# A fused three-branch attention block: the norm and transpose head merged into the first projections, and weight slots handed out as they come free

**Profiler page.** How to read it: one execution, slowest core, us unless ns; L and a number is a source line. 1 busy time by engine, 2 the same in 40 slices (tenths; PEclk the granted TensorE clock), 3 DMA queues, 4 the chain that set the end, 5 groups by cost and what they waited for, 6 DMA issues and landing times.

```text
span 1215.2 us, 19224 instructions; the slowest of 8 cores (1201.9 to 1215.2 us)
## 1 busy us (share of the span) xinstructions
PE 1031.1 (85%) x6256; PEld 501.5 (41%) x6256; DVE 660.1 (54%) x827; ACT 503.0 (41%) x755; POOL 379.1 (31%) x334
## 2 busy tenths in 40 slices
PE   2627999988888999998589998886789997999996
PEld 1512555544444544463134443232334443444442
DVE  2623455755866477766276766777652221222266
ACT  4511655432334644452255555454422221222275
POOL 0202333333445333455443111211133334333300
PEclk9867999998998999998799999898999998999999
DMA  9894121112005121210921010510160104700088
GB/s 226 175 120 115 18 31 23 19 19 35 1 1 71 18 35 20 36 32 23 126 42 30 4 19 1 70 19 1 18 87 1 18 1 42 98 1 1 8 288 277
DMA packets 66241, 65.85 MB, mean 54 GB/s; under 512 B 2656, under 2 KB 58976, under 8 KB 65888
## 3 DMA queue, kind: packets, MB, share of 16 engines
q0 software_dynamic: 55200, 30.41, 21.2%
q1 hardware_dynamic: 10944, 34.21, 8.9%
HBM read 86.63 MB, written 8.39 MB: 78 GB/s over the span
## 4 chain that ended last, share of the span: by engine, by line
PE 66%; DMA 11%; DVE 9%; issue 6%; ACT 3%; POOL 3%; SPq 1%; DVEq 0%; ACTq 0%; POOLq 0%
PE psall L506 32%; PE psall L370 20%; DMA ring<-w_in 4%; DMA xs<-x 3%; PE psall L818 3%; DVE t L964 3%; PE psall L871 3%; PE psall L1012 3%; PE psall L576 2%; DMA rp<-rpbg 1%; DVE pA L1001 1%; PE psall L988 1%; DMA out<-on 1%; POOL ring L99 1%; DVE tF L615 1%
## 5 line engine op out<-in xcount | busy, mean ns | idle before, releaser
L506 PE MATMUL psall<-hT,ring 128*128 128x512 bf16 x1536 | 393.8, 397 | 16.8 <-DMA ring<-w_in 15.2
L506 PEld LDWEIGHTS psall<-hT,ring 128*128 128x128 bf16 x1536 | 144.5, 101 | 209.2 <-issue 74.4
L370 PE MATMUL psall<-hT,ring 128*128 128x512 bf16 x768 | 184.2, 383 | 11.8 <-DMA ring<-w_in 7.3
L1136 DVE TENSOR_TENSOR tt<-psall,sg 128x512 f32<-128x512 f32 x96 | 66.2, 691 | 189.5 <-ACT sg L1125 186.1
L1125 ACT ACTIVATE sg<-psall,mb_sb 128x512 f32<-128x512 f32 x96 | 65.8, 688 | 185.2 <-PE psall L370 185.2
L580 POOL TENSOR_TENSOR qT<-t,t 128x512 bf16<-128x512 f32 x48 | 65.7, 1370 | 171.9 <-DVE t L578 163.6
L370 PEld LDWEIGHTS psall<-hT,ring 128*128 128x128 bf16 x768 | 75.4, 98 | 104.7 <-issue 15.9
L506 PE MATMUL psall<-ring,hT 128*128 128x256 bf16 x896 | 114.4, 278 | 3.6 <-ACT vA L526 3.6
L563 ACT ACTIVATE multi<-psall 128x512 bf16<-128x512 f32 x96 | 57.3, 597 | 144.0 <-PE psall L506 143.6
L568 DVE TENSOR_TENSOR t<-psall,multi 128x512 f32<-128x512 f32 x96 | 66.2, 690 | 85.3 <-ACT multi L563 56.0
L827 ACT ACTIVATE pA<-psall 128x896 bf16<-128x896 f32 (+1 forms) x80 | 77.9, 974 | 81.3 <-PE psall L818 77.1
(11 more groups left out here) (103 smaller groups left out, 1234.7 us busy)
## 6 DMA issues: line engine op xcount, KB each, us to landing
ring<-w_in POOLq DMA_DIRECT2D x44, 512.0 KB, 9.2
xs<-x SPq DMA_DIRECT2D x32, 512.0 KB, 5.3
out<-on SPq DMA_DIRECT2D x16, 512.0 KB, 3.6
rp<-rpbg SPq DMA_DIRECT2D x16, 224.0 KB, 2.5
ring<-w_mem POOLq DMA_DIRECT2D x4, 512.0 KB, 11.6
ring<-w_out POOLq DMA_DIRECT2D x4, 512.0 KB, 26.0
ring<-w_br POOLq DMA_DIRECT2D x3, 512.0 KB, 7.6
wbr<-w_br POOLq DMA_DIRECT2D x3, 512.0 KB, 10.7
```

What stands on the lines that cost most here:

```text
L370: m = pe.matmul(banks[bank_i][0:ncols, 0:n_], lhsT=wv[:, c, col0:col0 + ncols], rhs=r, start=(c == 0), stop=(c == nchunk - 1))
L506: m = pe.matmul(banks[bank][:, cols], lhsT=lhs_fn(c), rhs=rhs_fn(c), start=(c == 0), stop=(c == 7))
L1136: sch.op("dve", lambda e: e.tensor_tensor(out=tts[b][:, :], in0=banks[3 + b][:, :], in1=sgs[b][:, :], op=ALU.mult), reads=[bkey(3 + b), (" ...
```

**Old kernel.**

| what | value |
|---|---|
| time, median of 3 | 1215.34 us (1214.52 to 1216.82) |
| the profiled execution: its time, span of its slowest core (core 2) | 1216.84 us, 1215.2 us |
| spans of the 8 cores | 1201.9 to 1215.2 us |
| mean granted TensorE clock of the cores | 0.943 to 0.951 of full speed |
| busy of PE / DVE / ACT / POOL, share of the span | 85% / 54% / 41% / 31% |
| chain that ended last: PE, DMA, DVE, issue | 66%, 11%, 9%, 6% |
| first score matmul | 122.4 us after the start |

**Computes.**

```python
h = rmsnorm(x) * pre_norm
parts = split(h @ w_in)            # w_in: 1024 x 11264
# A: 3 groups (dilation 1, 4, 16) x 8 heads of 64: banded attention, |i-j| <= 64 positions in the
#    dilated sequence; rotary on the first 16 dims of q and k; groups summed by softmax denominators
# B: 8 heads of 64: neighbourhood attention on a 32 x 64 grid, with a relative bias
# C: 4 heads of 128: attention to (rmsnorm(mem) * mem_norm) @ w_mem_kv
y = sum(sigmoid(gate_logits[b] + bias[b]) * ((out[b] * silu(g[b])) @ w_branch[b]) for b in "ABC")
out = x + rmsnorm(y @ w_out) * post_norm
```

**Modification.**

- The x tiles go to eight buffers that are parts of the accumulators accn and accd (not yet in use), the squares to za, the normed tiles to the buffers of the probabilities, and the gain vectors to the second v buffer. The head's own buffers and its barrier are gone.
- Per round of a loop over 20 rounds, one tile is normed, the one before it is transposed, and up to three chunks of projections whose tiles were transposed at least a round before are emitted: v and q, k of the first pair, then q, k of the second. What is left of the second pair's goes into the first window.
- The projections read hT by tile, so that they wait for their tiles only.
- The rotary tables come as 16 rows each instead of 128, copied to two places of tables that are filled with 1 and 0 first.
- One weight load is issued at the start, the second and third when tiles 0 and 2 have landed, the others after tile 15. A load takes whichever slot of the ring came free first.
- A chunk's permute matmul and what follows (`late`) is placed after the second half of the next projection, no longer after its first half; the last three v chunks of a window go behind the projections. v, rotary and gate chunks hold their PSUM bank while they are half done. The gate chunks of a finished pair begin later in their window.

```diff
...
-    def inherit(self, new, old):
-        st = self.state.get(old)
-        if st:
-            self.state[new] = [st[0], dict(st[1])]
+    def inherit(self, new, *olds):
+        d = {}
+        for old in olds:
+            st = self.state.get(old)
+            if st:
+                for src, t in list(st[1].items()) + ([(st[0][3], st[0])] if st[0] else []):
+                    k = (t[0],)
+                    if k not in d or d[k][2] < t[2]:
+                        d[k] = t
+        self.state[new] = [None, d]
...
 class WQ:
-    def __init__(self, sch, ring, specs, first=2):
+    def __init__(self, sch, ring, specs, first):
         self.sch = sch
         self.ring = ring
         self.specs = specs
         self.issued = 0
-        self.released = set()
+        self.free = list(range(len(ring)))
+        self.slot = {}
         self.limit = first
-        self.extra = ()
         self.try_issue()
...
-    def unlimit(self, extra_reads=()):
-        self.limit = None
-        self.extra = tuple(extra_reads)
+    def allow(self, limit, after=()):
+        self.limit = limit
+        self.sch.deps("pool", list(after), [])
         self.try_issue()
-        self.extra = ()
+
+    def view(self, j):
+        src, nch = self.specs[j]
+        return self.ring[self.slot[j]][:, 0:nch * src.shape[1]].rearrange("p (c n) -> p c n", c=nch)
 
     def try_issue(self):
-        n = len(self.ring)
-        while self.issued < len(self.specs):
+        while self.issued < min(len(self.specs), self.limit) and self.free:
             j = self.issued
-            if self.limit is not None and j >= self.limit:
-                break
-            if j >= n and (j - n) not in self.released:
-                break
-            slot = j % n
+            s = self.slot[j] = self.free.pop(0)
             src, nch = self.specs[j]
-            ncols = src.shape[1]
-            dst = self.ring[slot][:, 0:nch * ncols].rearrange("p (c n) -> p c n", c=nch)
-            self.sch.dma("pool", out=dst, in_=src.rearrange("(c p) n -> p c n", p=128),
-                         reads=list(self.extra), writes=[("ring", slot)], semkey="ring%d" % slot)
+            self.sch.dma("pool", out=self.view(j), in_=src.rearrange("(c p) n -> p c n", p=128),
+                         writes=[("ring", s)], semkey="ring%d" % s)
             self.issued += 1
 
     def get(self, j):
         assert j < self.issued, (j, self.issued)
-        slot = j % len(self.ring)
-        src, nch = self.specs[j]
-        ncols = src.shape[1]
-        v = self.ring[slot][:, 0:nch * ncols].rearrange("p (c n) -> p c n", c=nch)
-        return v, ("ring", slot)
+        return self.view(j), ("ring", self.slot[j])
 
     def release(self, j):
-        self.released.add(j)
+        self.free.append(self.slot[j])
         self.try_issue()
 
...
-    wq = WQ(sch, ring, specs)
+    wq = WQ(sch, ring, specs, 1)
...
-        pipeline_n([p0_job(tt) for tt in range(18)], [2, 1, 1, 1])
-        sch.barrier()
...
-        sch.dma("sp", out=ropeC, in_=c_ropeC[:, :], writes=["ropeC"], semkey="const4")
-        sch.dma("sp", out=ropeS, in_=c_ropeS[:, :], writes=["ropeS"], semkey="const5")
+        for (t_, c_, k_, v_) in ((ropeC, c_ropeC, "ropeC", 1.0), (ropeS, c_ropeS, "ropeS", 0.0)):
+            sch.op("dve", lambda e: e.memset(t_, v_), writes=[(k_, 0), (k_, 1)])
         sch.dma("sp", out=perm[:, :], in_=c_perm[:, :], writes=["perm"], semkey="const6")
...
+        held = set()
+
+        def dbank(hold=False):
+            while True:
+                b = DENSE[ring_next("d", len(DENSE))]
+                if b not in held:
+                    break
+            if hold:
+                held.add(b)
+            return b
...
-                st["bx"] = dbank()
-                mm_group(st["bx"], lambda c: wv[:, c, jj * 128:jj * 128 + 128], lambda c: hT[:, c, sl], 0, 4, [wk])
+                st["bx"] = dbank(True)
+                mm_group(st["bx"], lambda c: wv[:, c, jj * 128:jj * 128 + 128], lambda c: hT[:, c, sl], 0, 4,
+                         [wk] + hkeys(4 * tb, 4))
 
             def c1():
                 wv, wk = wq.get(idx[wname])
                 bx = st["bx"]
+                held.discard(bx)
...
-        def interleave(jobs, extra, lag):
+        def interleave(jobs, extra, tail):
             out_ = []
-            pend = []
+            pend = None
             extra = list(extra)
+            nx = max(0, len(extra) - tail)
+            rest = extra[nx:]
+            extra = extra[:nx]
             for n, (ch, late) in enumerate(jobs):
                 out_.append(ch[0])
-                if len(pend) >= lag:
-                    p_ = pend.pop(0)
-                    out_[-1] = (lambda a=ch[0], b=p_: (a(), b()))
-                out_.append(ch[1])
-                pend.append(late)
-                goal = len(extra) * (len(jobs) - n - 1) // len(jobs)
+                out_.append(ch[1] if pend is None else (lambda a=ch[1], b=pend: (a(), b())))
+                pend = late
+                goal = nx * (len(jobs) - n - 1) // len(jobs)
                 while len(extra) > goal:
                     out_.append(extra.pop(0))
-            out_ += pend
+            if rest:
+                out_.append(lambda a=rest[0], b=pend: (a(), b()))
+                out_ += rest[1:]
+            else:
+                out_.append(pend)
             return out_
...
-        wq.release(idx["A00v"])
-        for f_ in interleave(qk_jobs(0), [], 1):
-            f_()
+        xss = [a_[:, i // 2, 1024 * (i % 2):1024 * (i % 2) + 1024] for a_ in (accn, accd) for i in range(4)]
+        sqs = [za[:, i, :].bitcast(F32) for i in range(4)]
+        hbs = [p_[:, :, :].rearrange("p a b -> p (a b)") for p_ in ps]
+        gvec = vAs[1][:, :, :].rearrange("p a b -> p (a b)").bitcast(F32)
+        gbc, gbm = gvec[:, 0:1024], gvec[:, 1024:2048]
+        NX = 8
+        stat = es_.enter_context(sb("stat", [128, 4, 3], F32))
...
+        def x_load(tt):
+            i = tt % NX
+            sch.dma("sp", out=xss[i], in_=x_src(tt), writes=[("xs", i)], semkey="xs%d" % i)
+
+        def x_norm(tt):
+            i, i3 = tt % NX, tt % 4
+            xs, sq, hb = xss[i], sqs[i3], hbs[i3]
+            ss, rs, rstd = stat[:, i3, 0:1], stat[:, i3, 1:2], stat[:, i3, 2:3]
+            sch.op("act", lambda e: e.activation(out=sq, in_=xs, func=AF.Square, accum_out=ss),
+                   reads=[("xs", i)], writes=[("sqj", i3), ("ss", i3)])
+            sch.op("act", lambda e: e.activation(out=rs, in_=ss, func=AF.Sqrt, bias=epsT[:, 0:1], scale=1.0 / D),
+                   reads=[("ss", i3), "eps"], writes=[("rs", i3)])
+            sch.op("dve", lambda e: e.reciprocal(out=rstd, in_=rs), reads=[("rs", i3)], writes=[("rstd", i3)])
+            g_, gk = (gbc, "gbc") if tt < 16 else (gbm, "gbm")
+            sch.op("dve", lambda e: e.scalar_tensor_tensor(out=hb, in0=xs, scalar=rstd, in1=g_, op0=ALU.mult,
+                                                           op1=ALU.mult),
+                   reads=[("xs", i), ("rstd", i3), gk], writes=[("p", i3)])
...
+        todo = []
+        pend = None
+        qk0 = qk_jobs(0)
+        for tb in range(4):
+            for kp in (2 * tb, 2 * tb + 1):
+                for u, f_ in enumerate(v_chunks(0, 0, 0, kp)):
+                    todo.append((2 * kp + u, f_))
+            for which in range(2):
+                ch, late = qk0[4 * which + tb]
+                todo.append((4 * tb + 3, ch[0]))
+                todo.append((4 * tb + 3, ch[1] if pend is None else (lambda a=ch[1], b=pend: (a(), b()))))
+                pend = late
+        nmain = len(todo) + 1
+        for n, f_ in enumerate(interleave(qk_jobs(1), [], 0)):
+            todo.append((min(15, 4 * (n // 2 % 4) + 3), f_ if n else (lambda a=f_, b=pend: (a(), b()))))
+        for tt in range(NX):
+            x_load(tt)
+            if tt == 0:
+                sch.dma("sp", out=gbc, in_=g_pre[:, :], writes=["gbc"], semkey="const3")
+            if tt == 3:
+                for (t_, c_, k_) in ((ropeC, c_ropeC, "ropeC"), (ropeS, c_ropeS, "ropeS")):
+                    for h in range(2):
+                        sch.dma("sp", out=t_[64 * h:64 * h + 16, :], in_=c_[:, :], writes=[(k_, h)],
+                                semkey="%s%d" % (k_, h))
+        did = 0
+        for it in range(20):
+            if it < 18:
+                x_norm(it)
+                if it + NX < 18:
+                    x_load(it + NX)
+                if it + NX == 15:
+                    sch.dma("sp", out=gbm, in_=g_mem[:, :], writes=["gbm"], semkey="const8")
+                if it + NX == 17:
+                    sch.dma("sp", out=maskA, in_=c_mask[:, :, :, :], writes=["maskA"], semkey="const7")
+                    sch.dma("sp", out=colm[:, :, :], in_=c_colmask[:, :, :], writes=["colm"], semkey="const9")
+            if it in (0, 2):
+                wq.allow(2 + it // 2, after=[("xs", it)])
+            if it == 12:
```

(109 more changed lines are left out.)

**Forecast.** The prediction took TensorE to bound the kernel, with 1031 of 1215 us busy, but not in its head. Its terms summed as 42 + 7 + 3 = 52, so 1163 us, range 1150 to 1179.

**Effect.** Faster: a run takes 5.1% less time than it did.

The changed kernel takes 1153.49 us (median of 4 executions, 1151.51 to 1155.26), against 1215.5 us of the kernel before on the same chip. The ratio is 0.9489, 95% interval 0.947 to 0.9508, so it is 62 us or 5.1% faster.

A forecast was written before the change was run, and what follows sets the result against it.

The forecast's parts named there:

- 42 us from the head: Head, before the first score matmul: barrier gone, smaller rotary loads and projections between transposes start score work near 80, giving 42 us.
- 7 us from the merge: Merge stage: most of a 9.89 us wait for a weight whose slot was free but not in turn goes, 7 us.
- 3 us from the order of chunks: Rotary permute half a chunk later and three v chunks behind the last save 3 us of ACT and GpSimd waits.
- Run without a gap it would end at 78.5: Head: TensorE's 54.5 us of work from 24 us on, run without a gap, would end at 78.5.
- score work starts near 80: End of the head: with some gaps but a better clock, score work starts near 80, which gives back 42 us.
- the barrier waited for weights of no use yet: Head: the barrier waits for weight loads not yet needed, 36.99 us on the chain, to 92.2.
- the projections waited for small tables behind two rotary tables of 1 MB: Head: projections wait 11.05 us for small tables behind two 1 MB rotary tables; the change cuts these to 128 KB each.
- Rounds of 6 us per tile: Head, slower case: 20 rounds of 6 us reach 122 us, a first-window wait adds some 5, 1220 us; chance slower 0.02.

**Why the prediction was right on the sum, and where its terms were wrong.**

The prediction was 1163 us (1150 to 1179), and 1153.5 us was measured. The sum came out within its range by luck: one term was too large by 17.5 us and two were too small by 15.6 and 12.5. It had three terms: 42 us from the head, 7 us from the merge, 3 us from the order of chunks.

**The main cause.** The kernel got 62 us faster because TensorE stands still less for transfers and evictions, and this in three places of similar size, each shown by undoing it. In the head (24.5 us) it was the barrier's wait for seven weight loads, and the rotary tables: the kernel before with only these waits lightened, and nothing overlapped, had its head shortened by 19.9 us and ran 17.6 us faster; the changed kernel with the barrier alone put back lost 13.4 us in the head. In the branch A windows (18.5 us) it was the order of the chunks: with the old order alone put back they took 420.0 us, as before, in place of 401.4. In branch B and the merge (13.6 and 5.9 us) it was the slots: handed out in turn again, these stages took 15.2 and 6.7 us more, less 6.7 us in the A windows. In all, TensorE was idle 40.8 us less and busy 22.1 us less; the second part is the clock, as the matmuls are the same.

**The head, 42 us forecast, 24.5 measured.** The step that failed: the work from 24 us on was put at 54.5 us, "Run without a gap it would end at 78.5", and gaps, less what a better clock gives, were put at 1.5 us: "score work starts near 80". It started at 94.6 (mean of the cores). On core 5 (94.9 us) TensorE's work after 24 us did come down to 45.7 us, by the clock and by 4.5 us done earlier, but the gaps were 25.2 us: 12.3 for the q weights, and 12.9 in which a transpose waited for a tile being normed. That the q and k projections under the loads would fill TensorE's idle time was right for the later rounds, where a tile took 3.48 us with them and 3.38 without. But a filler that waits stops everything behind it in program order. The request for the q weights was described as waiting for tile 0; it names the buffer, which at that line already belongs to the load of tile 8, and so goes out at 30.1 us. TensorE stood still for 12.3 us, and the transposes with it. Nor was that order the whole reason: with the request made as it was meant the head shortened by 1.9 us only: the two weight loads took 23 and 26 us beside the x tiles, and TensorE then waited for the k weights until 43.1 us. With the first q and k projections placed behind the loop the head took 85.5 us and the kernel 1149.2 us, ratio 0.9435 against 0.9489, no slower. The overlap, which the forecast counted as the way to 80 us, gave nothing.

**The barrier and the tables.** The forecast said that the barrier waited for weights of no use yet, and that the projections waited for small tables behind two rotary tables of 1 MB. The first is shown by the barrier put back alone. The tables were lightened only together with the weights, so their own share is not shown; with 16 rows in place of 128 the wait for a small table behind weight loads was still there, at 7.7 us on the chain.

**The order of chunks, 3 us forecast, 18.6 measured.** The mechanism was right, the size was not. The step: the new places "should save 3 us of short waits". The profile before had these waits at 12.9 and 11.6 us on core 5; they fell to 1.6 and 3.5. On top comes the clock, which the forecast left out here: from 231 to 367 us it was granted at 0.95 before, at 1.00 with the new order, and at 0.94 with the old order put back. With the old order TensorE is idle 10.5 us more and busy 8.9 us more over the windows and the stretch behind them, with the same work, so about half of the term is waits and half clock. Both return with the order; that the waits pull the clock down is likely, but no run changed one without the other. The Trainium skill (TensorE: Matmul & The Clock Gate, The HAM clock gate) says of the clock that "the default state is throttled, and activity releases the throttle". The trace agrees: fewer pauses, and the stretch stays at the upper of the two levels, 2.4 GHz.

That the windows with the old order came back to the time before, to 0.1 us, is partly chance. Two other parts of the change act there and nearly cancel: work moved into the head, which makes them 5.6 us shorter (with the first q and k projections behind the loop they took 407.0 us), and the free slots, which make them 6.7 us longer.

**The slots, 7 us forecast, 19.5 us in two stages, 12.8 after a loss elsewhere.** The merge's term was right (5.9 us; 6.7 when undone). What failed was to look for slots held back only where the chain named a weight. In branch B the chain named a bias load of 11.40 us, at 588 us, which stood behind a burst of six weight loads: the ring in turn had held them back until one slot came free. That is worth 13.6 us, and the forecast had nothing for it. Against it stand 6.7 us that the slots cost in the A windows (394.7 with slots in turn, 401.4 with free slots). This is the same harm moved: the loads that now go out early, at 458 to 472 us, hold up another bias load (9.8 us on core 5), ScalarE waits for it, and TensorE waits 3.3 to 6.2 us for ScalarE on every core.

**The other side.** Rounds of 6 us per tile were named as the way to a slower kernel. Once the weights were in they took 3.5 us, so it never came near.

**What to carry to other kernels.**

Work put under loads pays only if it can't wait itself: an in-order engine that stops for a filler's operand also stops the work that kept the loads going, so check when the filler's own data lands, with the competing transfers running. When a barrier is removed, ask first which of its waits were needed; here lightening two of them, a change of some ten lines, gave four fifths of what the whole rebuilt head gave. Weight loads do their harm where they land together, on a small load that something waits for, and not only where a weight is late. Handing slots out as they come free spreads the loads, and can move that harm instead of ending it: here it cost 6.7 us in one stage of the 19.5 that it gave in two others.

**What the runs showed of the hardware.**

A 512 KB weight load (bf16 in the buffer, read as 1 MB of fp32) took 12.4 us when asked for at 30 us, as the tile rounds came to a stop, and 23 and 26 us when asked for at 9.8 and 17.4 us, beside them. A bias load of 224 KB took 2.5 us in the median of sixteen, and 4.1, 9.8 and 12.6 us beside weight loads.

With many short pauses TensorE's matmuls also took longer. Pauses of about 1 us at permutes and up to 4.3 us at scores in the A windows came with a granted clock of 0.95 over 136 us; with most of them gone it was 1.00, and 897 matmuls were executed in the time of 828. From the first score matmul of branch A to that of branch B the order with the pauses cost 10.5 us more idle time and 8.9 us more busy time for the same matmuls.
